# An encoder layer on one core: index queries stacked as soon as they are stored, adaLN weight loads held until the first stack has landed, adaLN sums placed behind each unit's evacuation

## The chip, the core and the metric

The kernel runs on one core of one Trainium2 chip. Its time is the device time of one execution in microseconds (us). Engines: PE (TensorE), DVE (VectorE), ACT (ScalarE), POOL (GpSimd) and SP (SyncE, which here only issues DMAs); ACT issues DMAs too. Each engine runs its own instructions in order and waits on semaphores for the others.

## The reference, cut to what matters

One layer, sequence 1024, model width 1024, float32. The adaLN modulation `mod` has 6 x 1024 numbers; the first two sixths are needed before the input projection, the other four only behind it.

```python
mod = cond @ w_ada[l] + b_ada[l]
sh1, sc1, g1, sh2, sc2, g2 = [m[:, None, :] for m in jnp.split(mod, 6, axis=-1)]
h = rms_norm(x, norm1_g[l]) * (1.0 + sc1) + sh1
z = h @ w_in[l]
za, zq, zk, zv, zqi, zki, zwi, zc, zdq, zdk, zdv = jnp.split(z, offs, axis=-1)
yb = dsa_mixer(zq, zk, zv, zqi, zki, zwi, ...)   # score = sum_h wi_h * relu(qi_h . ki), top 256 keys
...
x = x + g1 * (y @ w_out[l])
h = rms_norm(x, norm2_g[l]) * (1.0 + sc2) + sh2
x = x + g2 * conv_glu(h, ...)
```

## The kernel before

Every product of PE is made from two parts of each operand, a rounded high part (`w_hi`, made by ACT in `hi(n)`) and the rest (`w_lo`, made by POOL in `lo(n)`). A weight matrix is cut into **units** of 128 output columns by 1024 inputs (512 KB). The input projection is units 0 to 18 (`N_IN = 19`); units 0 to 3 are made first, interleaved, in `first_units`. Then PE runs `gemm(n)` for n = 4 to 18, one after the other: eight steps of six matmuls each (128x512). `gemm(n)` waits for `w_lo` of its unit. There are two slots of `w_raw`, `w_hi` and `w_lo`, used in turn.

Index scores: units 0 and 1 give the index queries `qi`. ACT evacuates them (`evac`), stores both parts into DRAM (`store_index_queries`, four DMAs of 512 KB, semaphore `qi_stored`) and reads them back in another layout, a **stack** for one block of 128 queries: `stack_queries(b)`, three DMAs of 128 KB into `qi_st`, semaphore `qi_loaded[b % 2]`, which has 48 when the three have landed. From unit 5 (`DOT_UNIT`) to unit 14 PE makes one index product `dot(i)` after each step of a unit, 80 in all (line 1904). ACT applies relu to it (`relus`, line 794, four products at a call, two calls a unit), and DVE adds it to `score` (lines 1330 and 1333). Four PSUM banks hold the products, so `dot(i)` waits until product i - 4 has been added. The last product of a unit is its eighth.

The rest of adaLN: columns 16 to 47 of `mod` (each 128 numbers) go two by two, a **pair** n for each unit n = 3 to 18, through two buffers `w_ada1`:

- SP loads columns c and c + 1 (line 506, 512 KB each), where column c waits until column c - 2, which used the same buffer, has been summed (`ada_rest_summed`);
- POOL multiplies each by `cond` (`ada_products(n)`, line 607);
- ACT sums each over its row (`ada_sums(n)`, line 856, semaphore `ada_rest_summed`).

What stands in which order is written out by hand in one loop over n on each engine. In iteration n SP loads unit n + 2 and then pair n. POOL makes `lo(n + 1)`, for n below 7 the low part of a query or key unit (`query_key_lo(n)`), then `ada_products(n)`, and in n = 14 two, in n = 16 four steps of the pooling mixer behind them (lines 581 to 588). ACT makes `hi(n + 1)`, a first call of `relus`, DMAs, `ada_sums(n - 1)`, a second call of `relus`, and `evac(n)` (line 843), which waits for the end of `gemm(n)` (for n of 4, 5 and 6 a second copy `qk_hi`, line 848, follows). In iteration 15 four, and in 16 two copies `v_evac` (line 810) come behind `evac`; PE's transposes for them (line 1912) stand between units 15 and 16, and 16 and 17. Ahead of the loop ACT copies the index keys (line 875), and SP waits for units 0 and 1 (`unit_done`) before it starts on pair 3.

Of the kernel before, what the change touches and what calls it, by code (L numbers as in the profile page):

```python
# [55 lines left out]
TOP_BLOCKS = range(2, NBLK)  # L56
# [21 lines left out]
def build(nc, a, out):  # L78
    with ExitStack() as ctx:
# [152 lines left out]
        def r(ap):  # L232
            return ap.bitcast(F32R)
# [50 lines left out]
        unit_done = sem("unit_done")  # L284
# [4 lines left out]
        qi_stored = sem("qi_stored")  # L289
        qi_loaded = [sem(f"qi_loaded_{i}") for i in range(2)]  # L290
# [103 lines left out]
        N_FIRST = 4  # L394
# [12 lines left out]
        ADA_UNIT = 3  # L407
# [41 lines left out]
        def _(sp):  # L449
# [40 lines left out]
                load_ada(i)  # L490
            load(4)
            load(5)
            sp.wait_ge(unit_done, 2)
            for n in range(ADA_UNIT, N_IN):
                if n >= N_FIRST:
                    load(n + 2)
                if n == U_A + 2:
                    sp.wait_ge(bias_row_stored, 16)
                    sp.wait_ge(v_out, 4)
                    sp.dma_start(swa_bias_in[:], bass.AP(tensor=f_dram, offset=HEADS * (S + P), ap=[[1, P], [S + P, HEADS], [1, 2 * P]])).then_inc(swa_table_loaded, 16)  # L500
                    sp.wait_ge(dots_done, len(DOTS))
                    sp.dma_start(pool_w[:], a["pool_w"]).then_inc(pool_w_loaded, 16)
                for c in (16 + 2 * (n - ADA_UNIT), 17 + 2 * (n - ADA_UNIT)):
                    if c >= 18:
                        sp.wait_ge(ada_rest_summed, c - 17)
                    sp.dma_start(w_ada1[:, c % 2], wa[:, c]).then_inc(ada_w_rest[c % 2], 16)
# [55 lines left out]
        def _(pool):  # L562
# [5 lines left out]
            def lo(n):  # L568
                hi_t, lo_t = w_of(n)
                raw = w_raw[:, n % 2]  # L570
                pool.wait_ge(w_hi_ready, n + 1)
                if n == U_KIWI:
                    raw, hi_t, lo_t = raw[:, :, 64:], hi_t[:, :, 64:], hi_t[:, :, 64:]
                pool.tensor_tensor(r(lo_t), raw, hi_t, ALU.subtract).then_inc(w_lo_ready, 1)  # L574
# [27 lines left out]
            def ada_products(n):  # L602

                for c in (16 + 2 * (n - ADA_UNIT), 17 + 2 * (n - ADA_UNIT)):
                    pool.wait_ge(ada_w_rest[c % 2], 16 * (n - ADA_UNIT + 1))
                    t = w_ada1[:, c % 2]
                    pool.tensor_tensor(t, t, cond[:], ALU.mult).then_inc(ada_weighted, 1)  # L607
# [5 lines left out]
                    pool.wait_ge(qk_stored, 32 * (n - U_Q))  # L613
                pool.tensor_tensor(qk_lo[:], qk_f[:], qk_hi[:], ALU.subtract).then_inc(qk_lo_ready, 1)

            ada_products(ADA_UNIT)
            query_key_lo(U_Q)
            for n in range(N_FIRST, N_IN):
                if n == U_C:

                    pool.wait_ge(norm_lo, N1)
                    pool.memset(zc[0][:, 0:16], 0.0).then_inc(pool_padded, 1)
                    pool.memset(zc[1][:, 0:16], 0.0).then_inc(pool_padded, 1)
                lo(n + 1)
                if n < U_V:
                    query_key_lo(n)
                if n < N_IN - 1:
                    ada_products(n)
                if n >= U_POOL:
                    pool.wait_ge(w_lo_ready, n + 2)  # L630
                if n == U_POOL:
                    pool.wait_ge(unit_out, U_C + 2)
                    pool.wait_ge(dots_done, len(DOTS))
                    pool.wait_ge(pool_padded, 2)
                    doubled(zc[0], 1, win_a, 0)
                    doubled(win_a, 2, win_b, 64)
                    pool.sem_inc(pool_summed, 1)
                elif n == U_POOL + 2:
                    pool.wait_ge(pool_scaled, 2)
                    pool_out(0, 0, win_a)  # L640
                    pool_out(0, 64, win_b)
                elif n == U_POOL + 3:
                    doubled(zc[1], 1, win_a, 0)
                    doubled(win_a, 2, win_b, 0)
                elif n == U_POOL + 4:
                    doubled(win_b, 4, win_a, 0)
                    doubled(win_a, 8, win_b, 64)
                    pool.sem_inc(pool_summed, 1)
# [33 lines left out]
            for h in range(2):  # L682
# [16 lines left out]
                for j in range(2):  # L699
                    n = nb + N_OUT + j  # L700
                    pool.wait_ge(w_hi_ready, n + 1)
                    pool.tensor_tensor(r(up_lo[j][:]), w_raw[:, n % 2], up_hi[:, j], ALU.subtract).then_inc(w_lo_ready, 1)
                for g, nf, nu, nd, f0 in group_bases(h):
                    F = 2 + NF * h + f0
                    if (h, g) == (0, 2):
                        late_masked_bias(FIRST_LATE)
                        for f in range(nf):
                            for j in range(2):
                                late_masked_bias(FIRST_LATE + 2 * f + j + 1)
                                n = nu + 2 * f + j + 2  # L710
# [19 lines left out]
        def _(act):  # L730
# [81 lines left out]
            def stack_queries(b):  # L812

                for j, part in enumerate((0, 1, 0)):
                    act.dma_start(qi_st[IDX_DIM * j:IDX_DIM * j + IDX_DIM, b % 2],
                                  qi_dram.ap()[part].rearrange("h d s -> d h s")[:, :, P * b:P * b + P]
                                  ).then_inc(qi_loaded[b % 2], 16)

            def evac(n):
                act.wait_ge(unit_done, n + 1)  # L820
                src = ps[:, bank_of(n):bank_of(n) + 2].rearrange("p b c -> p (b c)")
                f = ACT.Copy
                if n == U_KIWI:
                    dst, src = kiwi_lo[:], src[64:]
                elif n < U_KIWI:
                    dst = r(qi_hi[:, n])
                elif n < U_V:
                    if n > U_Q:
                        act.wait_ge(qk_lo_ready, n - U_Q)
                    dst = qk_f[:]  # L830
                elif n < U_C:
                    dst = stage[n - U_V][:]
                elif n < U_DQ:
                    dst = zc[n - U_C][:, 16:]
                elif n < U_DK:
                    dst = dq[:, n - U_DQ]
                elif n == U_DK:
                    dst = dk[:]
                elif n == U_DV:
                    dst = stage[2][:]  # L840
                else:
                    dst, f = za_t[:, n - U_A], ACT.Gelu_apprx_tanh
                act.activation(dst, src, f).then_inc(unit_out, 1)
                if U_Q <= n < U_V:
                    act.wait_ge(unit_out, n + 1)
                    if n > U_Q:
                        act.wait_ge(qk_stored, 32 * (n - U_Q))
                    act.activation(r(qk_hi[:]), qk_f[:], ACT.Copy).then_inc(qk_hi_ready, 1)


            def ada_sums(n):

                for c in (16 + 2 * (n - ADA_UNIT), 17 + 2 * (n - ADA_UNIT)):
                    act.wait_ge(ada_weighted, c - 15)
                    t = w_ada1[:, c % 2]
                    act.activation(t, t, ACT.Copy, accum_out=ada[:, c:c + 1]).then_inc(ada_rest_summed, 1)
# [16 lines left out]
            act.wait_ge(kiwi_summed, 1)  # L873
            for j in range(2):
                act.activation(r(ki_st[IDX_DIM * j:IDX_DIM * j + IDX_DIM]), kiwi[0:IDX_DIM], ACT.Copy).then_inc(ki_hi_ready, 1)

            for n in range(N_FIRST, N_IN):
                if n > N_FIRST:
                    hi(n + 1)
                step = n - DOT_UNIT  # L880
                if 0 <= step < DOT_STEPS:
                    relus(2 * step)
                if U_Q < n <= U_V:
                    act.wait_ge(qk_lo_ready, n - U_Q)
                    for part, t in enumerate((qk_hi, qk_lo)):
                        act.dma_start(qk_dram.ap()[part, 2 * (n - 1 - U_Q):2 * (n - U_Q)].rearrange("h d s -> (h d) s"),
                                      t[:]).then_inc(qk_stored, 16)
                if U_V + 1 <= n < U_V + 1 + HEADS:
                    act.wait_ge(qk_stored, 128)
                    for part in range(2):  # L890
                        act.dma_start(k_st[HD * part:HD * part + HD, n - U_V - 1],
                                      qk_dram.ap()[part, HEADS + n - U_V - 1]).then_inc(k_loaded, 16)
                ada_sums(n - 1)
                if n == N_FIRST:
                    act.wait_ge(qi_stored, 64)
                    for b in TOP_BLOCKS[:2]:
                        stack_queries(b)
                if n == U_POOL + 2:
                    act.wait_ge(pool_summed, 1)
                    pool_scale(0, win_a, 2)  # L900
                    pool_scale(64, win_b, 4)
                if 0 <= step < DOT_STEPS:
                    relus(2 * step + 1)
                evac(n)
                if n == U_A:
                    for g in range(4):
                        v_evac(g)
                if n == U_A + 1:
                    for g in range(4, 6):
                        v_evac(g)  # L910
# [1429 lines left out]
```

## Time and profile before

| | us |
|---|---|
| median of three runs | 1280.93 (1280.34 to 1284.77) |
| the profiled execution, its own time | 1289.74 |
| its span (first to last instruction) | 1288.0 |
| PE busy | 1214.2 (94%) |
| PE weight load busy | 1003.6 (78%) |
| DVE busy | 711.4 (55%) |
| POOL busy | 629.1 (49%) |
| ACT busy | 577.6 (45%) |

The profiled execution is one execution with the profiler on, and it is 8.8 us longer than the median; 1.7 us of its time lie outside its span. Times in the rows are microseconds from the start of the span. A busy share is an average over stages: the input projection's units 4 to 18 lie between about 82 and 281 us, and only this stretch is touched by the change.

### The profile page before, as it was taken

What the parts mean: (1) busy time and instruction counts of PE and PEld (TensorE: products, weight loads), DVE (VectorE), ACT (ScalarE), POOL (GpSimd) and SP (SyncE); (2) the same over time, 40 slices, a digit from 0 to 9 for tenths busy, and PEclk for the clock granted to TensorE, in tenths of its full rate; (3) what the DMA queues carried; (4) which work ended last, traced back from release to release, by engine and by line L of the source; (5) the groups of instructions that cost most, each with busy time, mean ns of one, the idle gap of its engine ahead of it and who ended that gap; (6) DMA issues with size and microseconds to landing.
All of it is one profiled execution on the core that took longest, in us unless ns stands there. A gap on an engine that the chain in (4) does not pass through costs nothing.

```text
span 1288.0 us, 17115 instructions
## 1 busy us (share of the span) xinstructions
PE 1214.2 (94%) x5722; PEld 1003.6 (78%) x5722; DVE 711.4 (55%) x1407; ACT 577.6 (45%) x993; POOL 629.1 (49%) x317
## 2 busy tenths in 40 slices
PE   2797999997999999999999999999999999999997
PEld 1685788875788888888878887888888888888876
DVE  6852778896766798889993434443511112211224
ACT  4244666545663444224421677452544234422443
POOL 1144665793304255445554655434355445544554
PEclk9998999996799999999999999999999999999998
DMA  8456664450112222332224443424222222222234
GB/s 314 156 213 188 209 173 150 154 155 23 50 67 81 82 82 98 98 115 95 93 89 140 134 136 130 147 66 147 82 98 98 98 98 98 97 89 94 96 101 144
DMA packets 58664, 153.91 MB, mean 119 GB/s; under 512 B 6601, under 2 KB 20297, under 8 KB 58609
## 3 DMA queue, kind: packets, MB, share of 16 engines
q1 hardware_dynamic: 47472, 135.12, 31.6%
q10 hardware_dynamic: 11136, 18.09, 4.5%
q8 instruction: 30, 0.49, 0.2%
q14 instruction: 26, 0.20, 0.1%
HBM read 142.66 MB, written 10.52 MB: 119 GB/s over the span
## 4 chain that ended last, share of the span: by engine, by line
PE 44%; issue 24%; POOL 15%; DVE 11%; ACT 3%; DMA 2%; POOLq 0%; ACTq 0%; SPq 0%; DVEq 0%
PE ps L1880 10%; PE ps L1881 10%; PE ps L1883 10%; POOL w_lo L565 10%; DVE unread L1350 4%; POOL act_lo L724 3%; PE ps L2171 2%; PE ps L1904 1%; PE ps L1859 1%; PE ps L1860 1%; PE ps L2150 1%; PE ps L2160 1%; DMA qi_st<-qi_dram 1%; PE ps L1976 1%; PE ps L1864 1%
## 5 line engine op out<-in xcount | busy, mean ns | idle before, releaser
L565 POOL TENSOR_TENSOR w_lo<-w_raw,w_hi 128x1024 fp32r<-128x1024 f32 x148 | 355.0, 2399 | 436.3 <-ACT w_hi L736 436.3
L1880 PE MATMUL ps<-h_hi,w_hi 128*128 128x512 f32 x896 | 355.2, 396 | 0.3 <-POOL w_lo L574 0.3
L1881 PE MATMUL ps<-h_lo,w_hi 128*128 128x512 f32 x896 | 350.4, 391 | 0.0
L1883 PE MATMUL ps<-h_hi,w_lo 128*128 128x512 f32 x896 | 331.5, 390 | 0.0
L736 ACT ACTIVATE w_hi<-w_raw 128x1024 fp32r<-128x1024 f32 x148 | 156.8, 1059 | 335.7 <-PE ps L1883 328.0
L1883 PEld LDWEIGHTS ps<-h_hi,w_lo 128*128 128x128 f32 x896 | 168.5, 188 | 36.0
L1880 PEld LDWEIGHTS ps<-h_hi,w_hi 128*128 128x128 f32 x896 | 169.1, 189 | 35.2 <-POOL w_lo L574 0.7
L1881 PEld LDWEIGHTS ps<-h_lo,w_hi 128*128 128x128 f32 x896 | 169.2, 189 | 32.5
L1752 DVE SCALAR_TENSOR_TENSOR ps<-conv_in,conv_w,ps 128x512 f32<-128x512 f32 x44 | 33.2, 754 | 207.7 <-ACT ps L1148 207.7
L1880 PE MATMUL ps<-act_hi,w_hi 128*128 128x512 f32 x352 | 140.2, 398 | 5.0 <-POOL act_lo L724 2.6
L1883 PE MATMUL ps<-act_hi,w_lo 128*128 128x512 f32 x352 | 137.4, 390 | 0.0
L1881 PE MATMUL ps<-act_lo,w_hi 128*128 128x512 f32 x352 | 137.3, 390 | 0.0
L1700 DVE SCALAR_TENSOR_TENSOR x<-ps,mod,x 128x512 f32<-128x512 f32 (+1 forms) x64 | 48.0, 750 | 159.4 <-PE ps L1883 159.2
L1350 DVE TENSOR_SCALAR_CACHE_REDUCE unread<-score,trial 128x640 uint8<-128x640 f32 (+1 forms) x124 | 130.5, 1076 | 2.2
L607 POOL TENSOR_TENSOR w_ada<-w_ada,cond 128x1024 f32<-128x1024 f32 x32 | 76.6, 2404 | 45.0 <-DMA w_ada<-in_w_ada 44.8
L1880 PEld LDWEIGHTS ps<-act_hi,w_hi 128*128 128x128 f32 x352 | 66.3, 188 | 20.5 <-POOL act_lo L724 5.1
L1883 PEld LDWEIGHTS ps<-act_hi,w_lo 128*128 128x128 f32 x352 | 66.2, 188 | 14.0
L1881 PEld LDWEIGHTS ps<-act_lo,w_hi 128*128 128x128 f32 x352 | 66.3, 188 | 12.5
L1333 DVE SCALAR_TENSOR_TENSOR score<-ps,wis,score 128x512 f32<-128x512 f32 (+3 forms) x70 | 46.0, 657 | 31.6 <-ACT ps L794 27.3
L724 POOL TENSOR_TENSOR act_lo<-act_f,act_hi 128x512 f32 x38 | 49.7, 1308 | 26.3 <-ACT act_hi L1160 26.1
L794 ACT ACTIVATE ps<-ps 128x512 f32<-128x512 f32 (+3 forms) x80 | 39.2, 502 | 43.8 <-PE ps L1904 43.7
L1155 ACT ACTIVATE conv_t<-ps 128x512 f32<-128x512 f32 x44 | 26.4, 599 | 70.6 <-DVE ps L1756 70.6
(255 smaller groups left out, 1862.9 us busy)
## 6 DMA issues: line engine op xcount, KB each, us to landing
w_raw<-in_w SPq DMA_DIRECT2D x173, 512.0 KB, 3.3
w_ada<-in_w_ada SPq DMA_DIRECT2D x48, 512.0 KB, 4.2
x_sb<-in_x SPq DMA_DIRECT2D x4, 1024.0 KB, 9.7
q_st<-qk_dram SPq DMA_DIRECT2D x32, 128.0 KB, 4.1
out<-fin_o ACTq DMA_DIRECT2D x16, 256.0 KB, 2.1
qi_st<-qi_dram ACTq DMA_DIRECT2D x18, 128.0 KB, 6.2
qk_dram<-qk_hi ACTq DMA_DIRECT2D x4, 512.0 KB, 2.7
qk_dram<-qk_lo ACTq DMA_DIRECT2D x4, 512.0 KB, 3.7
```

The lines of the kernel that those rows point to most:

```text
L565: pool.tensor_tensor(r(w_lo[:, slot]), w_raw[:, slot], w_hi[:, slot], ALU.subtract).then_inc(w_lo_ready, 1)
L607: pool.tensor_tensor(t, t, cond[:], ALU.mult).then_inc(ada_weighted, 1)
L724: pool.tensor_tensor(r(act_lo[:, u + 2 * i]), act_f[:, u], act_hi[:, u + 2 * i], ALU.subtract).then_inc(act_lo_ready, 1)
L736: act.activation(r(w_hi[:, slot]), w_raw[:, slot], ACT.Copy).then_inc(w_hi_ready, 1)
L794: act.activation(ps[:, 4 + i % 4, 0:n], ps[:, 4 + i % 4, 0:n], ACT.Relu, scale=IDX_DIM ** -0.5).then_inc(relu_ready, 1)
L1333: dve.scalar_tensor_tensor(out=dst, in0=ps[:, 4 + i % 4, 0:n], scalar=wgt, in1=dst, op0=ALU.mult, op1=ALU.add).then_inc(scores_added, 1)
L1350: dve.tensor_scalar(unread[:, b % 2, 0:P * (b + 1)], sc_of(b), limit, None, op, ALU.add, accum_out=found[:, b - HB:b - HB + 1]).then_inc(k ...
L1700: dve.scalar_tensor_tensor(out=o, in0=ps[:, bank], scalar=gate, in1=o, op0=ALU.mult, op1=ALU.add).then_inc(residual_added, 1)
L1752: dve.scalar_tensor_tensor(out=ps[:, u], in0=conv_in[:, u, 1:HALF + 1], scalar=conv_w[:, w_row, 1:2], in1=ps[:, u], op0=ALU.mult, op1=ALU. ...
L1880: pe.matmul(ps[:, bank], r(hi_t[:, kk]), r(xh(kk)), start=(i == 0), stop=False)
L1881: pe.matmul(ps[:, bank], r(hi_t[:, kk]), r(xl(kk)), start=False, stop=False)
L1883: mm = pe.matmul(ps[:, bank], r(lo_t[:, kk]), r(xh(kk)), start=False, stop=last_k)
```

## The change

SP issues the weights of unit 6 ahead of pair 3, and pair 3 waits until the first stack has landed (`qi_loaded[0]` at 48) where it waited for units 0 and 1. ACT issues the first two stacks right after the index keys are copied and the stores have landed; they stood behind `ada_sums(3)`. POOL makes `ada_products(3)` behind `lo(5)`, where it stood ahead of `query_key_lo(3)`. ACT makes `ada_sums(n - 1)` behind `evac(n)`, where it stood ahead of the second call of `relus`. Buffers, instructions and their number stay as they are.

```diff
@@ SP
             load(4)
             load(5)
-            sp.wait_ge(unit_done, 2)
+            load(N_FIRST + 2)
+            sp.wait_ge(qi_loaded[0], 48)
             for n in range(ADA_UNIT, N_IN):
-                if n >= N_FIRST:
+                if n > N_FIRST:
                     load(n + 2)
@@ POOL
-            ada_products(ADA_UNIT)
             query_key_lo(U_Q)
             for n in range(N_FIRST, N_IN):
...
                 lo(n + 1)
+                if n == N_FIRST:
+                    ada_products(ADA_UNIT)
                 if n < U_V:
                     query_key_lo(n)
@@ ACT
+            act.wait_ge(qi_stored, 64)
+            for b in TOP_BLOCKS[:2]:
+                stack_queries(b)
 
             for n in range(N_FIRST, N_IN):
...
-                ada_sums(n - 1)
-                if n == N_FIRST:
-                    act.wait_ge(qi_stored, 64)
-                    for b in TOP_BLOCKS[:2]:
-                        stack_queries(b)
...
                 evac(n)
+                ada_sums(n - 1)
                 if n == U_A:
                     for g in range(4):
                         v_evac(g)
```

ACT's instructions from iteration 12 into iteration 13 of its loop, before: `dq` and `dk` are the evacuations of units 12 and 13, `w_hi` is `hi`, `w_ada` are the sums of a pair, `ps` are relus.

```order
L843 ACTIVATE dq<-ps 128x1024
L743 ACTIVATE w_hi<-w_raw 128x1024
L794 ACTIVATE ps<-ps 128x512 x4
L856 ACTIVATE w_ada_115,ada<-w_ada_115 128x1024 x2
L794 ACTIVATE ps<-ps 128x512 x4
L843 ACTIVATE dk<-ps 128x1024
```

The same place with the change:

```order
L845 ACTIVATE dq<-ps 128x1024
L858 ACTIVATE w_ada_115,ada<-w_ada_115 128x1024 x2
L745 ACTIVATE w_hi<-w_raw 128x1024
L796 ACTIVATE ps<-ps 128x512 x8
L845 ACTIVATE dk<-ps 128x1024
```

The two sums went from the middle of a unit to behind the next evacuation, ahead of `hi` and of all eight relus.

POOL's instructions from the low part of unit 4 (`w_first`) on, before: `qk_lo` is `query_key_lo`, `w_lo` the low part of unit 5 and then of unit 6, `w_ada` the products of a pair.

```order
L574 TENSOR_TENSOR w_first_110<-w_raw,w_first_110 128x1024
L607 TENSOR_TENSOR w_ada_115<-w_ada_115,cond 128x1024 x2
L614 TENSOR_TENSOR qk_lo<-qk_f,qk_hi 128x1024
L574 TENSOR_TENSOR w_lo<-w_raw,w_hi 128x1024
L614 TENSOR_TENSOR qk_lo<-qk_f,qk_hi 128x1024
L607 TENSOR_TENSOR w_ada_115<-w_ada_115,cond 128x1024 x2
```

The same place with the change:

```order
L575 TENSOR_TENSOR w_first_110<-w_raw,w_first_110 128x1024
L615 TENSOR_TENSOR qk_lo<-qk_f,qk_hi 128x1024
L575 TENSOR_TENSOR w_lo<-w_raw,w_hi 128x1024
L608 TENSOR_TENSOR w_ada_115<-w_ada_115,cond 128x1024 x2
L615 TENSOR_TENSOR qk_lo<-qk_f,qk_hi 128x1024
L608 TENSOR_TENSOR w_ada_115<-w_ada_115,cond 128x1024 x2
L575 TENSOR_TENSOR w_lo<-w_raw,w_hi 128x1024
```

The products of pairs 3 and 4 now both stand between the low parts of units 5 and 6.

## Rows read from the trace of the kernel before

**Rows 1.** Waits of PE, 60 to 420 us: who waited, total us, times, longest.

```profile
PE ps L1904 <- DMA qi_st<-qi_dram: 9.2, 1, 9.2
```

**Rows 2.** Windows: length, busy us (instructions) by engine, granted PE clock, DMA share, GB/s.

```profile
106.00:108.00 2.00, 2.00 (x6) 1.61 (x6) 0.62 (x1) 0.47 (x1) 2.00 (x2) 0.50 0.00 0
...
120.00:282.00 162.00, 161.12 (x725) 131.62 (x723) 129.01 (x341) 95.69 (x162) 114.47 (x53) 1.00 0.54 167
```

**Rows 3.** Timeline around the first stack: start, length, engine, line, what, idle before.

```profile
86.77 2.12 ACT L875 ACTIVATE ki_st<-kiwi 32x1024 fp32r<-32x1024 f32 x2
...
94.07 1.01 ACTq L815 DMA_DIRECT2D qi_st<-qi_dram  x2
94.10 1.37 SPq L506 DMA_DIRECT2D w_ada<-in_w_ada  x2
...
95.12 2.77 ACTq L815 DMA_DIRECT2D qi_st<-qi_dram  x4
...
105.72 0.66 PE L1904 MATMUL ps<-ki_st,qi_st 96*128 96x384 f32 x1 [9.24 <-DMA qi_st<-qi_dram]
...
111.11 0.34 PE L1904 MATMUL ps<-ki_st,qi_st 96*128 96x384 f32 x1
...
118.88 0.34 PE L1904 MATMUL ps<-ki_st,qi_st 96*128 96x384 f32 x1
```

**Rows 4.** Landings: index stores 82.7, 83.1; stack issues 95.1; 119.3 to 120.1; key store 92.4.

```profile
DMA to landing us min/median/max: 9.6/10.3/11.0
DMA to landing us min/median/max: 10.5/10.5/10.5
DMA to landing us min/median/max: 4.9/5.0/6.4
qk_dram<-qk_lo ACTq DMA_DIRECT2D x1, 512.0 KB, 4.1
```

**Rows 5.** Line 506, its 32 loads of adaLN columns, issue to landing.

```profile
DMA to landing us min/median/max: 3.1/4.2/8.1
```

**Rows 6.** Timeline, pair 12: first sum, evacuation 13, low part 15, unit 14's last relu.

```profile
215.92 1.05 ACT L856 ACTIVATE w_ada<-w_ada 128x1024 f32<-128x1024 f32 x1
...
222.37 1.02 ACT L843 ACTIVATE dk<-ps 128x1024 f32<-128x1024 f32 x1
223.28 1.06 ACT L743 ACTIVATE w_hi<-w_raw 128x1024 fp32r<-128x1024 f32 x1
...
225.59 2.40 POOL L574 TENSOR_TENSOR w_lo<-w_raw,w_hi 128x1024 fp32r<-128x1024 f32 x1
...
234.78 0.58 ACT L794 ACTIVATE ps<-ps 128x512 f32<-128x512 f32 x1 [1.03 <-PE ps L1904]
```

**Rows 7.** Timeline, pair 9: first sum, and the low part of unit 12.

```profile
178.93 1.06 ACT L856 ACTIVATE w_ada<-w_ada 128x1024 f32<-128x1024 f32 x1 [0.96 <-issue]
...
189.78 2.40 POOL L574 TENSOR_TENSOR w_lo<-w_raw,w_hi 128x1024 fp32r<-128x1024 f32 x1
```

**Rows 8.** Timeline: first sum of pair 13, evacuation 14, low part and start of unit 16.

```profile
228.82 1.05 ACT L856 ACTIVATE w_ada<-w_ada 128x1024 f32<-128x1024 f32 x1
...
235.28 1.02 ACT L843 ACTIVATE stage<-ps 128x1024 f32<-128x1024 f32 x1
...
242.58 2.40 POOL L574 TENSOR_TENSOR w_lo<-w_raw,w_hi 128x1024 fp32r<-128x1024 f32 x1 [0.18 <-POOL win_b L581]
...
247.66 0.47 PE L1880 MATMUL ps<-h_hi,w_hi 128*128 128x512 f32 x1
```

**Rows 9.** Timeline: first sum of pair 15, evacuation 16, low part and start of unit 18.

```profile
249.46 1.10 ACT L856 ACTIVATE w_ada<-w_ada 128x1024 f32<-128x1024 f32 x1
...
258.85 1.03 ACT L843 ACTIVATE za_t<-ps 128x1024 f32<-128x1024 f32 x1 [5.19 <-PE ps L1883]
...
264.73 2.60 POOL L574 TENSOR_TENSOR w_lo<-w_raw,w_hi 128x1024 fp32r<-128x1024 f32 x1
...
270.44 0.39 PE L1880 MATMUL ps<-h_hi,w_hi 128*128 128x512 f32 x1
```

## The prediction

> **What bounds the kernel now.** I read the windows by stage first, to see which engine is full where; then the waits of PE; then the timeline and the landings of the DMAs around the one long wait; then, pair by pair, how far each low part of a unit's weights is ahead of the unit that needs it. From 120 to 282 us PE is busy for 161.1 of 162.0 us at full clock [rows 2]: units 6 to 18 stand back to back and PE sets the time. Whatever makes one of these units start late is paid in full. The one long wait of PE is ahead of them: index product 0 waits 9.2 us for the first stack [rows 1, 3]. Behind it the granted clock is at 0.50, the 1.2 GHz level [rows 2]. The two steps from 105.72 to 111.11 us take 5.4 us, the five from there to 118.88 take 1.55 each [rows 3], so the slow clock costs another 2.3. That wait and its clock, 11.5 us, are the most that an earlier stack can bring.
>
> **Part 1, the stack.** Its first transfer was issued at 94.07 [rows 3]. The last index store, issued at 83.08, took 11.0 us to land [rows 4], which is 94.08. So it was the stores that the stack waited for, and being issued earlier on ACT would bring nothing by itself. What makes the stores land earlier is that two of three 512 KB loads on SP's queue no longer stand before them. Bounds for the last store: 4.1 us from issue to landing, as a 512 KB store with nothing ahead [rows 4], hence 87.2, and 94.1 as before. ACT itself is free at 88.9 [rows 3]. I take 89.5, nearer to the quiet row. The third transfer of the stack is issued 1.05 later [rows 3] and lands in 4.9 to 6.4 when it does not share with adaLN loads, against 10.5 [rows 4]: with 6.4 that is 97.0. Product 0 then goes at 97.0, half a microsecond behind the step ahead of it. 8.7 of the 9.2 us are gone.
>
> **Part 2, the held loads.** The pair 3 loads now start at 97.0. On ACT their sums stand ahead of `hi(6)` and of the first relus, and product 4 waits until product 0 has gone through relu and addition. What is queued behind the sums is therefore PE itself. The first load lands after the median 4.2, the second, 0.4 later in issue and beside the second stack and the key stores, after 6.1, between median and maximum [rows 5]: 101.2 and 103.5. Each product is one POOL instruction of the size of a low part, 2.4 us [rows 6]: done at 103.6 and 106.0. Second sum 1.05, `hi(6)` 1.06 [rows 6]: 108.1. Relu and addition of 384 columns, estimated at 0.6 each from ACT's 1.05 for 1024: 109.4. PE reaches product 4 at 97.0 + 4 x 1.55 = 103.2, so it waits 6.2 us there, and I let the slow clock cost its 2.3 again. Product 7 falls at 109.4 + 3 x 1.55 + 2.3 = 116.4, against 118.88. On POOL the key part of unit 4, the products of pair 4 (loads issued at 104.9 and 107.1 when the sums free the buffers, landed at 109.1 and 111.3) and the low part of unit 6 follow: 116.3. Unit 6 starts at 116.5 in place of 119.0: **a lead of 2.5 us**. With quiet loads and a store landing at ACT's 88.9 the lead is 6.3; with the stores as late as before it is -4. Both ends go into the range.
>
> **Part 3, sums behind the evacuation.** The sums of pair n - 1 free the buffers for the loads of pair n; the products of pair n stand on POOL ahead of the low part of unit n + 2. So moving the sums moves four things behind them: SP's two loads, POOL's two products, the low part, and PE's unit. In the old place the chain from first sum to the end of the low part takes 215.92 to 227.99, 12.1 us [rows 6]; beside key loads 178.93 to 192.18, 13.25 [rows 7]. These are its two bounds; the loads will now be issued clear of the key loads, so I take 12.1.
>
> Unit 15 as the example. The sums would start at 223.28, behind evacuation 13, and not at 215.92: 7.4 later. The low part of unit 15 ended at 227.99; PE could start unit 15 at 234.5, 0.3 ahead of the last relu of unit 14 [rows 6]. Room 6.5, so unit 15 starts 0.9 late, or 0.7 where unit 14 was 0.2 late itself. A unit that starts late gives room to the next, so about every second one waits. The same step for units 7 to 15 (units last 12.0 to 13.2; units 5, 6, 8 and 10 have 1.35 of stack issue ahead of their evacuation, 5 and 6 also a second copy) gives 3.0, 0, 1.8, 0.2, 1.6, 0.7, 0.7, 0.2 and 0.7, together **8.9**.
>
> Unit 16: the sums go from 228.82 to 236.2 (0.91 behind evacuation 14), 7.4 later. Its low part ended at 244.98, behind two pooling steps, with 2.7 of room before 247.66 [rows 8]. 4.7 late, of which unit 15's wait has paid 0.7: **4.0**. The four copies `v_evac` behind the sums come 2.1 later, which this wait hides; without it they would cost PE's transposes about 2.
>
> Unit 18: the sums go from 249.46 to 259.8, 10.3 later, since they stood far ahead of evacuation 16. Four pooling steps stand between the products and this low part, which ended at 267.33 with 3.1 of room [rows 9]. **7.2 late.**
>
> Behind unit 18 the last sums push ACT's gate copies by 2.1. There ACT waits for DVE's softmax anyway; I cost this at nothing, at 2.1 if that cover is gone. A slow clock behind the 7.2 us wait would add up to 2.3; I leave it for the range.
>
> **Sum.** -2.5 + 8.9 + 4.0 + 7.2 = +17.6 us. Against the profiled execution's 1289.7 that is 1307.3. That execution is 8.8 above the median of the runs; the change is a difference, so I forecast 1280.9 + 17.6 = 1298.5. The bounds of lead and chain give +13.8 (lead 6.3) to +24.5 (chain 13.25): 1295 to 1305.
>
> The Trainium skill ("DMA: Bandwidth & Descriptors", section "Anatomy of one DMA — SWDGE (gpsimd) path") gives a DMA as about 2.0 us plus its bytes at 436 GB/s, fitted for DMAs issued from GpSimd; 512 KB would be 3.2 us, an estimate. The quickest load here took 3.1, the median 4.2 [rows 5], so the trace agrees for a load that is alone and not for the pairs. By the rule both loads of a pair land in 3.2, the chain is 11.6, and the sum would be about +15.
>
> **The rivals.**
>
> *The chain is shorter.* Both loads of a pair land at the minimum 3.1 [rows 5], the products go back to back, the chain is 11.0 to 11.5, and the lead is the upper 6.3. Then most units up to 15 start in time, but the two late ones still wait: +7.6 to +11, 1288 to 1292. For it: the minimum is there. Against it: POOL waits for the second load of nearly every pair, since the weights of a unit are loaded right behind.
>
> *No lead.* The stores land at 94 as before, because it is their own four transfers that take the time. Product 0 goes at 101.5, then the same wait for the sums: lead -4, +24, 1305. For it: the stores took 9.6 and 11.0. Against it: a store with nothing ahead took 4.1 [rows 4].
>
> *Faster: the lead holds.* Product 4 does not wait, the full 11.5 us stay, and the low parts come in time. It decides at the chain: with the whole lead the kernel breaks even where the chain from sum to low part falls to about 10.5 us, and gains 0.5% at 8. That would be 1275; with no wait left at all, 1269.4. No row comes near: the shortest is 12.1.
>
> *Longer.* Chain 13.25 and the slow clock behind each longer wait: +25 to +28, 1306 to 1309.
>
> **How the numbers follow.** The forecast (1295 to 1305) has a chance of 0.62, the shorter chain 0.20, no lead 0.08, longer 0.06, faster 0.04. The predicted time is 1298.5. Below 1287 lie the gain and part of the shorter chain, above 1307 most of "longer": about 0.15 are left out of the range 1287 to 1307. 0.5% is 6.4 us, about what a measurement of this kernel can tell from no change. Slower by more than that: the forecast, no lead, longer, and three fifths of the shorter chain, 0.88. Within it: the rest of the shorter chain, 0.08. Faster: 0.04.
>
> **What would show it.** In the profile after: product 0 waits under 1 us for the stack; product 4 of unit 5 waits some 6 us for a score; unit 6 starts near 116.5. PE then has waits for `w_lo` that it did not have: some 1 to 3 us at every second unit from 7 on, about 5 between units 15 and 16 beyond the transposes, about 7 ahead of unit 18. The loads of a pair are issued 2 us behind an evacuation and POOL stands idle before its products. Unit 18 ends some 17 us later than at 281. The prediction is wrong if PE's units 7 to 18 stay back to back, if the stack still lands at 101 or later, or if the stage behind unit 18 gives the lateness back.

## The result and the profile after

| | before | with the change |
|---|---|---|
| median, us | 1282.85 (1280.34 to 1287.97, 4 runs) | 1306.18 (1304.30 to 1315.96, 4 runs) |
| the profiled execution, its own time | 1289.74 | 1306.3 |
| its span | 1288.0 | 1304.5 |

The ratio, estimated from all the runs, is 1.0192, 95% interval 1.0131 to 1.0253 (the quotient of the medians is 1.0182): the change makes the kernel slower, by 23.3 us between the medians. The forecast was +17.6, to 1298.5; the time is 7.7 above it, beyond the 1295 to 1305 of its bounds and just inside the outer range of 1287 to 1307.

The two profiled executions differ by only 16.6 us, because the one of before lost time in a later stage, which the change hardly touches: from the end of unit 18 to the end of the span it took 1005.9 us (1288.0 - 282.12) against 997.7 (1304.5 - 306.76). In all the kernels profiled below this stretch takes 997 to 1008 us, whatever was edited. So kernels are compared here by the end of unit 18, where PE begins on the transposes that follow it after a wait of 0.47. Timelines of PE, before and then with the change (start, length, engine, line, what, idle before):

```profile
282.59 1.09 PE L1946 MATMUL ps<-ident,za_t 128*128 128x128 f32 x8 [0.47 <-ACT za_t L843]
```

```profile
307.23 1.09 PE L1947 MATMUL ps<-ident,za_t 128*128 128x128 f32 x8 [0.47 <-ACT za_t L845]
```

Unit 18 ends at 282.12 before and at 306.76 after, 24.6 us later. That is the loss, and all of it has to be found ahead of this point.

**The early stack.** Timeline of the changed kernel, the rows that answer to [rows 3]:

```profile
90.52 2.84 ACTq L817 DMA_DIRECT2D qi_st<-qi_dram  x6
...
94.10 12.33 SPq L507 DMA_DIRECT2D w_ada<-in_w_ada  x4
...
97.16 0.34 PE L1905 MATMUL ps<-ki_st,qi_st 96*128 96x384 f32 x1
...
100.16 4.73 POOL L608 TENSOR_TENSOR w_ada<-w_ada,cond 128x1024 f32<-128x1024 f32 x2 [6.98 <-DMA w_ada<-in_w_ada]
...
104.92 1.06 ACT L858 ACTIVATE w_ada<-w_ada 128x1024 f32<-128x1024 f32 x1 [1.17 <-POOL w_ada L608]
...
105.98 1.04 ACT L745 ACTIVATE w_hi<-w_raw 128x1024 fp32r<-128x1024 f32 x1
106.93 0.47 ACT L796 ACTIVATE ps<-ps 128x384 f32<-128x384 f32 x1
...
108.17 0.69 PE L1905 MATMUL ps<-ki_st,qi_st 96*128 96x384 f32 x1 [4.64 <-DVE score L1331]
...
114.89 0.34 PE L1905 MATMUL ps<-ki_st,qi_st 96*128 96x384 f32 x1
```

The stack is issued at 90.52. It has landed by 94.10, when SP is let go, and product 0 does not wait at all. Then the pair 3 loads land (100.2), and the second sum, `hi(6)` and the first relu stand one behind the other on ACT (104.92, 105.98, 106.93) while PE waits 4.64 us at product 4. Product 7 is at 114.89 where it was at 118.88 [rows 3]: a lead of 4.0 us, with 0.8 against it already at the start of unit 4 (83.26 against 82.42; in the twelve profiles here it lies between 82.0 and 83.3, edited or not).

**The units behind it.** Waits of PE from 60 to 310 us, which answer to [rows 1] (who waited for whom, total us, times, longest):

```profile
PE ps L1881 <- POOL w_lo L575: 17.5, 7, 7.0
PE ps L1905 <- DVE score L1331: 5.5, 2, 4.6
PE ps L1913 <- ACT v L812: 2.4, 1, 2.4
```

The 9.2 us for the stack are gone, and 17.5 us for the low parts have come. Timeline of PE, its waits in units 7 to 18 one by one:

```profile
132.93 0.80 PE L1881 MATMUL ps<-h_hi,w_hi 128*128 128x512 f32 x1 [3.63 <-POOL w_lo L575]
...
162.09 0.50 PE L1881 MATMUL ps<-h_hi,w_hi 128*128 128x512 f32 x1 [2.17 <-POOL w_lo L575]
...
189.91 0.50 PE L1881 MATMUL ps<-h_hi,w_hi 128*128 128x512 f32 x1 [1.03 <-POOL w_lo L575]
...
217.20 0.50 PE L1881 MATMUL ps<-h_hi,w_hi 128*128 128x512 f32 x1 [1.33 <-POOL w_lo L575]
...
243.51 0.50 PE L1881 MATMUL ps<-h_hi,w_hi 128*128 128x512 f32 x1 [0.23 <-POOL w_lo L575]
...
258.36 0.66 PE L1913 MATMUL ps<-ident,stage 128*128 128x128 f32 x4 [2.36 <-ACT v L812]
261.21 0.80 PE L1881 MATMUL ps<-h_hi,w_hi 128*128 128x512 f32 x1 [2.19 <-POOL w_lo L575]
...
293.36 0.80 PE L1881 MATMUL ps<-h_hi,w_hi 128*128 128x512 f32 x1 [6.96 <-POOL w_lo L575]
```

They are the starts of units 7, 9, 11, 13, 15, 16 (two waits) and 18: every second unit, then the two late ones. The chain behind one of them, pair 15 to unit 18, which answers to [rows 9]; timeline:

```profile
274.67 1.03 ACT L845 ACTIVATE za_t<-ps 128x1024 f32<-128x1024 f32 x1 [11.97 <-PE ps L1884]
275.72 1.06 ACT L858 ACTIVATE w_ada<-w_ada 128x1024 f32<-128x1024 f32 x1
...
276.90 1.37 SPq L507 DMA_DIRECT2D w_ada<-in_w_ada  x2
...
280.16 2.40 POOL L608 TENSOR_TENSOR w_ada<-w_ada,cond 128x1024 f32<-128x1024 f32 x1 [11.97 <-DMA w_ada<-in_w_ada]
...
290.97 2.34 POOL L575 TENSOR_TENSOR w_lo<-w_raw,w_hi 128x1024 fp32r<-128x1024 f32 x1
```

Read it downward: evacuation 16, the sums behind it, the loads that they let go, a POOL that has stood idle for 12 us and makes the products, then (from 285.5, not shown) the four pooling steps, and the low part. The low part ends at 293.3, 17.6 us behind the first sum; unit 17, which began with evacuation 16, has ended at 286.4.

**The clock.** Windows from the start of unit 6 to the end of unit 18, before and then with the change (length, busy us and instructions of PE, PEld, DVE, ACT, POOL, granted PE clock, DMA share, GB/s); under the second, stretches behind the waits at units 7, 9, 16, 18, 11 and 13:

```profile
119.05:282.12 163.07, 162.19 (x729) 132.40 (x728) 129.37 (x341) 96.28 (x163) 114.59 (x53) 1.00 0.54 168
```

```profile
115.07:306.76 191.69, 170.89 (x729) 137.24 (x728) 126.94 (x341) 96.14 (x163) 112.38 (x53) 0.95 0.44 141
...
133.00:136.00 3.00, 3.00 (x7) 2.44 (x8) 2.83 (x9) 2.92 (x5) 2.35 (x1) 0.50 0.34 98
164.00:167.00 3.00, 3.00 (x9) 2.32 (x8) 0.75 (x1) 1.86 (x4) 0.15 (x1) 0.50 0.73 225
262.00:266.00 4.00, 4.00 (x11) 3.12 (x10) 3.79 (x14) 0.69 (x1) 4.00 (x3) 0.50 0.35 131
294.00:296.00 2.00, 2.00 (x6) 1.63 (x5) 0.00 (x0) 0.00 (x0) 2.00 (x2) 0.50 0.79 260
...
190.00:193.00 3.00, 3.00 (x13) 2.46 (x14) 2.42 (x8) 2.72 (x4) 0.00 (x0) 1.00 0.44 131
217.00:220.00 3.00, 2.80 (x12) 2.33 (x13) 2.58 (x10) 3.00 (x6) 0.15 (x1) 1.00 0.16 53
```

These two windows settle the account. PE runs the same 729 matmuls in both. It is idle for 0.9 us before (163.07 - 162.19) and 20.8 after: **19.9 us of new waits**. It is busy for 162.2 before and 170.9 after: **8.7 us more for the same matmuls**. Behind four of the waits the clock stood at 0.50, the 1.2 GHz level, while PE worked for some 3 to 5 us. By the granted clock of windows of half a microsecond that is 7.5 of the 8.7 (1.7, 1.7, 2.4 and 1.7 behind units 7, 9, 16 and 18; an estimate, PE's busy time in each window times what its clock lacks of 1.00). The other 1.2 are not accounted for one by one; the first matmul behind a wait takes longer at full clock too (0.50 at 189.91 and 217.20, where most take 0.40). With the lead, -4.0 + 19.9 + 8.7 = 24.6.

### The profile page after: what moved, and what is told of

Same layout as the page of the kernel before. It is cut to its first block, busy times and chain, and to the rows that moved or that the text cites. A ratio compares the mean times of both kernels' runs of the same rounds, so it can differ in the third digit from the quotient of the medians.

```text
span 1304.5 us, 17115 instructions
## 1 busy us (share of the span) xinstructions
PE 1212.4 (93%) x5722; PEld 996.9 (76%) x5722; DVE 713.1 (55%) x1407; ACT 576.7 (44%) x993; POOL 628.1 (48%) x317
## 4 chain that ended last, share of the span: by engine, by line
PE 38%; issue 25%; POOL 17%; DVE 10%; DMA 5%; ACT 4%; POOLq 0%; ACTq 0%; SPq 0%; DVEq 0%
POOL w_lo L566 9%; PE ps L1881 9%; PE ps L1882 9%; PE ps L1884 8%; DVE unread L1351 4%; POOL act_lo L726 3%; DMA w_ada<-in_w_ada 3%; PE ps L2172 2%; POOL w_ada L608 2%; POOL w_lo L575 1%; PE ps L1860 1%; PE ps L1861 1%; ACT w_ada L858 1%; PE ps L2161 1%; PE ps L2151 1%
## 5 line engine op out<-in xcount | busy, mean ns | idle before, releaser
L1881 PE MATMUL ps<-h_hi,w_hi 128*128 128x512 f32 x896 | 358.6, 400 | 17.6 <-POOL w_lo L575 17.5
L1881 PEld LDWEIGHTS ps<-h_hi,w_hi 128*128 128x128 f32 x896 | 170.9, 191 | 55.3 <-POOL w_lo L575 20.3
```

What stands on the lines that cost most here:

```text
L1881: pe.matmul(ps[:, bank], r(hi_t[:, kk]), r(xh(kk)), start=(i == 0), stop=False)
```

## The experiments

Two theories stood against each other at first. *The chain*: a later sum makes two loads, two products and a low part late, and PE waits for it. *ACT's order or the held loads*: PE waits because `hi` and the relus stand behind the sums, or because pair 3 started late and every pair inherits that. Later runs ask what held up the first stack, and what the slow clock costs. The kernel before had medians of 1282.85 to 1284.36 beside these runs, and the ratios are to those. Each diff is against the kernel that its expectation names first.

| kernel | median, us | ratio to before (95%) | unit 18 ends | PE waits for `w_lo`, us |
|---|---|---|---|---|
| before | 1282.85 | | 282.1 | 0.3 |
| the change | 1306.18 | 1.0192 (1.0131 to 1.0253) | 306.8 | 17.5 |
| sums_mid | 1281.06 | 0.9986 (0.9966 to 1.0005) | 278.5 | 0.3 |
| sums_behind_only | 1311.45 | 1.0234 (1.0188 to 1.0279) | 309.9 | 18.0 |
| products_behind_lo | 1300.06 | 1.0122 (1.0086 to 1.0158) | 296.9 | 0 |
| pairs_13_15_mid | 1301.34 | 1.0116 (1.0063 to 1.0169) | 292.1 | 9.1 |
| hi_ahead | 1318.28 | 1.0263 (1.0220 to 1.0307) | 315.9 | 27.0 |
| stack_ahead_only | 1275.77 | 0.9935 (0.9912 to 0.9958) | 274.5 | 0 |
| filled_waits | 1305.80 | 1.0174 (1.0123 to 1.0224) | 303.5 | 6.7 and fillers |
| late_low_parts | 1306.37 | 1.0183 (1.0133 to 1.0233) | 303.1 | 15.1 |
| pair_4_held | 1277.01 | 0.9960 (0.9935 to 0.9986) | 273.0 | 0.3 |
| pairs_one_unit_later | 1275.41 | 0.9932 (0.9907 to 0.9956) | 273.2 | 2.1 |

**sums_mid**: the fourth edit undone from unit 5 on.

```diff
+                if n > N_FIRST:
+                    ada_sums(n - 1)
                 if n == U_POOL + 2:
...
                 evac(n)
-                ada_sums(n - 1)
+                if n == N_FIRST:
+                    ada_sums(n - 1)
```

> The change with the sums of pairs 4 to 17 put back into the middle of the unit; sums(3) stay behind evac(4), and the stack, the held loads and the products of pair 3 stay as changed. Chain theory (a later sum makes two loads, two products and a low part late, and PE waits for it): PE's waits for w_lo after unit 6 go from 17.5 us to under 1, the 4.6 us wait of index product 4 stays, unit 18 ends 3 to 5 us earlier than in the kernel before: 1277 to 1280. Rival, held loads (pair 3 starts late, every pair behind it inherits that): the waits stay, 1295 to 1306.

The waits for `w_lo` fell to 0.3, and unit 18 ended 3.6 us ahead of the kernel before; the held loads were there as in the change. Its median, 1281.06, is 1.8 below before, which the interval does not tell from no change. Product 4 waited 5.5. So the loss is the fourth edit's, and the other three together, with `sums(3)` behind evacuation 4, bring little.

**sums_behind_only**: the fourth edit alone, from unit 5 on.

```diff
                 if n == N_FIRST:
+                    ada_sums(n - 1)
                     act.wait_ge(qi_stored, 64)
...
                 evac(n)
+                if n > N_FIRST:
+                    ada_sums(n - 1)
```

> The kernel before with one edit: the sums of pairs 4 to 17 behind the unit's evacuation. Chain theory: the same waits as with the whole change, some 19 us at units 7, 9, 11, 13, 16 and 18, and the half clock behind the longer ones, some 7 us, without a lead from the stack: 1283 + 26 = 1309, 1305 to 1312. Rival, held loads: nothing is held here, so 1283 and no waits.

1311.45, with 18.0 us of waits for `w_lo` and half clock behind those at units 7, 16 and 18. Nothing is held in this kernel, so the rival of the held loads is out.

**products_behind_lo**: the order on POOL, so that no low part stands behind loads.

```diff
                 lo(n + 1)
                 if n == N_FIRST:
-                    ada_products(ADA_UNIT)
+                    ada_products(n - 1)
                 if n < U_V:
                     query_key_lo(n)
-                if n < N_IN - 1:
-                    ada_products(n)
+                if n > N_FIRST:
+                    ada_products(n - 1)
```

> The whole change, with POOL's products of pair n moved from ahead of the low part of unit n + 2 to behind it; ACT's order is the changed one, w_hi and the relus come 2.1 us later as before. Chain theory: the low part no longer stands behind loads, so the waits for w_lo and the half clock behind them go: 1277 to 1280. Rival, ACT's order (PE waits because hi and the relus stand behind the sums): no change, 1306.

The waits for `w_lo` went to 0, which the chain theory says, but the time fell to 1300 only. The timeline of this kernel shows why:

```profile
119.54 4.67 POOL L608 TENSOR_TENSOR w_ada<-w_ada,cond 128x1024 f32<-128x1024 f32 x2
121.94 1.06 ACT L858 ACTIVATE w_ada<-w_ada 128x1024 f32<-128x1024 f32 x1 [4.84 <-POOL w_ada L608]
...
126.24 2.03 ACT L796 ACTIVATE ps<-ps 128x512 f32<-128x512 f32 x4
...
127.73 0.79 PE L1905 MATMUL ps<-ki_st,qi_st 96*128 96x512 f32 x1 [6.78 <-DVE score L1331]
```

Later products made the sums of pair 4 late, ACT stood 4.84 us in front of them, and the relus queued behind them kept PE from product 12 for 6.78 us, and from product 20 for another 6.33. From unit 8 to 15 PE then had no wait. I had looked at the low parts alone and not at what else stands behind the sums.

**pairs_13_15_mid**: two pairs of fourteen put back.

```diff
+                if n in (14, 16):
+                    ada_sums(n - 1)
                 if n == U_POOL + 2:
...
-                ada_sums(n - 1)
+                if n not in (14, 16):
+                    ada_sums(n - 1)
```

> The whole change, with the sums of pairs 13 and 15 alone back in the middle of their units. Chain theory: of PE's waits those for the low parts of units 16 (2.2) and 18 (7.0) go, and the half clock behind each (2.4 and 1.7); the waits at units 7 to 13 and the 2.4 us for the copies v stay: 1306 - 13 = 1293, 1290 to 1295. Rival, held loads or ACT's order: two of 14 places, so 1303 to 1306.

The waits at units 16 and 18 are gone and the one for the copies `v`, 2.36, stays. Unit 18 ends at 292.1, 14.7 earlier than with the change (13 expected). The median of its five runs, 1301.3 (1294.1 to 1308.8), shows only 4.8 of that; its profiled execution took 1007.7 us behind unit 18, 10 more than with the change. In 3.9 of these PE waits longer for `swa_pt` (5.93 against 2.03), and ACT stands idle for 2.66 ahead of it until POOL has finished a pair of adaLN products; what the rest is stays open. So the times, which lie between the two answers, do not decide here; the waits and the ends of unit 18 do.

**hi_ahead**: `hi` of the next unit ahead of the sums.

```diff
                     hi(n + 1)
+                    ada_sums(n - 2)
...
                 evac(n)
-                ada_sums(n - 1)
+                if n == N_IN - 1:
+                    ada_sums(n - 1)
```

> The whole change, with each pair of sums one step further back on ACT: behind hi of the next unit, ahead of its relus. Chain theory: w_hi comes 2.1 us earlier and the sums 1.1 later, so the low parts are later still: waits for w_lo about 1 us longer at each of five or six places, 1306 to 1313. Rival, ACT's order (late hi is what PE waits for): most of the 17.5 us goes, 1285 to 1290.

`w_hi` came earlier, the sums about 1 us later behind the evacuation, and PE waited 27.0 us for `w_lo` in place of 17.5. A late `hi` is not what PE waits for. At 1318 the loss is larger than I expected.

**stack_ahead_only**: the kernel before, the stack alone moved.

```diff
+                if n == N_FIRST:
+                    act.wait_ge(qi_stored, 64)
+                    for b in TOP_BLOCKS[:2]:
+                        stack_queries(b)
                 ada_sums(n - 1)
-                if n == N_FIRST:
-                    act.wait_ge(qi_stored, 64)
-                    for b in TOP_BLOCKS[:2]:
-                        stack_queries(b)
```

> The kernel before with one edit: the first two stacks issued on ACT ahead of sums(3), nothing held. If the stores are late because SP's loads stand before them (the prediction's part 1): the stores still land near 94, product 0 still goes near 105, and the time is that of before, 1281 to 1285. Rival, the stack was late because of its place on ACT: product 0 goes at 97 to 98 and the time is 1270 to 1276.

A miss, and by its ratio the best of the single edits: product 0 at 98.61, 0.9935 of before. The stores landed as late as ever (the last took 10.9 us), so the prediction's reading of them was right, and the stack was issued no earlier than before, at 94.26; but the stack's own six transfers landed in 3.2 us (median) where the last four had taken 8.9.

**pair_4_held**: the stack stays behind the sums, and SP waits.

```diff
+                if n == N_FIRST:
+                    sp.wait_ge(qi_loaded[0], 48)
                 for c in (16 + 2 * (n - ADA_UNIT), 17 + 2 * (n - ADA_UNIT)):
```

> The kernel before with one edit: SP waits for the first stack (qi_loaded[0] at 48) ahead of the loads of pair 4, and so of unit 7. The stack stays behind sums(3) on ACT, issued at 94 to 98 as before. If what kept the stack from landing were the three loads that SP issues beside it as soon as sums(3) are done: product 0 goes at 99 to 100 in place of 105.7 and the time is 1276 to 1279. If it was its place on ACT, or the stores, in some other way: product 0 stays at 105 and the time at 1282 to 1285.

Product 0 at 98.69, 0.9960 of before. Landings of what was issued at 95.1 to 98 in the kernel before, and at 94.2 to 98 in this one (size of each, median us to landing):

```profile
qi_st<-qi_dram ACTq DMA_DIRECT2D x4, 128.0 KB, 8.9
w_ada<-in_w_ada SPq DMA_DIRECT2D x1, 512.0 KB, 8.1
w_raw<-in_w SPq DMA_DIRECT2D x1, 512.0 KB, 9.9
```

```profile
qi_st<-qi_dram ACTq DMA_DIRECT2D x6, 128.0 KB, 3.2
```

So it was neither its place on ACT as such nor the stores alone: `sums(3)`, ahead of the stack, freed the buffers, and SP at once issued 1.5 MB beside it. From the first issue of the stack to product 0 it took some 11.6 us before, and some 4.3 in this kernel and in stack_ahead_only. The Trainium skill ("DMA: Bandwidth & Descriptors", section "Issuing engines are not separate DMA queues") says that DMAs started by different engines run on the same 16 DMA engines and interleave; the trace agrees, with 8.9 us beside SP's loads and 3.2 without.

**filled_waits**: PE kept at work in its waits.

```diff
+                filler = {8: 14, 10: 8, 17: 7, 19: 27}.get(ready, 0) if beside_unit else 0
+                if filler:
+                    pe.wait_ge(w_hi_ready, ready)
...
+                    for _ in range(filler):
+                        pe.matmul(ps[:, bank], r(hi_t[:, 0]), r(xh(0)), start=True, stop=True)
                 pe.wait_ge(w_lo_ready, ready)
```

> The whole change, with spare matmuls (128x512, products that the unit's first matmul overwrites) ahead of PE's wait for w_lo at units 7 (14), 9 (8), 16 (7) and 18 (27), a little shorter than each wait. The waits as such stay. If the half clock behind the waits is a cost of its own: it stays at 1.0 there and the time falls by 6 to 8 us, to 1298 to 1300. If the missing 7 us are longer waits and not the clock: 1306 to 1308.

Behind the waits at units 7, 9 and 18 the clock stayed at 1.00, but it fell to 0.50 at 187 (unit 11, a wait of 1.82 there) and at 258 to 262 (behind the wait for `v`, which has no filler). The stretch of units 6 to 18 became only 2.4 us shorter (189.3 against 191.7), and the median did not move, so the times do not tell the two answers apart. By the same estimate from the windows the half clock cost 3.4 us there in place of 7.5. Of the 4.1 that this gave back, 2.1 went into longer waits at units 11, 13 and 15 (4.7 us in place of 2.6), and why those grew was not separated.

**late_low_parts**: waits of a chosen length, in the kernel before.

```diff
+                for _ in range({9: 3, 11: 3, 13: 5, 15: 4}.get(n, 0)):
+                    plink(pool.tensor_tensor(r(lo_t), raw, hi_t, ALU.subtract))
                 pool.tensor_tensor(r(lo_t), raw, hi_t, ALU.subtract).then_inc(w_lo_ready, 1)
```

> The kernel before, with the low part of units 9, 11, 13 and 15 made 4, 4, 6 and 5 times over on POOL (3, 3, 5 and 4 more instructions of 2.4 us). The low part of a unit ends 4.4 to 6.5 us before it is needed, so PE should wait 1.3, 2.8, 7.5 and 3.1 us there. If a wait beyond some 2 us brings the half clock whatever makes PE wait, there are three stretches at 0.5 of some 3 to 4 us, and the time is 1283 + 14.7 + 5 to 6 = 1303. If the half clock came from what the adaLN loads do: 1297 or 1298.

PE waited 1.49, 2.74, 7.02 and 3.52 us. Windows behind these waits, and over units 6 to 18:

```profile
119.40:303.11 183.71, 167.92 (x729) 136.00 (x727) 127.54 (x341) 96.69 (x163) 149.15 (x68) 0.96 0.47 149
...
160.00:163.00 3.00, 2.93 (x13) 2.42 (x14) 2.31 (x8) 2.47 (x3) 3.00 (x3) 1.00 0.77 224
189.00:192.00 3.00, 3.00 (x8) 2.29 (x8) 0.75 (x1) 0.58 (x1) 3.00 (x2) 0.52 0.50 171
222.00:226.00 4.00, 3.74 (x9) 3.00 (x10) 0.00 (x0) 0.34 (x1) 4.00 (x3) 0.50 0.38 134
254.00:257.00 3.00, 3.00 (x8) 2.32 (x9) 2.83 (x11) 0.81 (x1) 3.00 (x2) 0.50 0.53 172
```

The same 729 matmuls took 5.7 us more (167.9 against 162.2) over three stretches of half clock, 1.9 each, and there is none behind the wait of 1.49. Here adaLN's order is that of before, and the half clock again stands right behind PE's longer waits. The repeats push POOL's products, and with them the adaLN loads, back too; but in filled_waits the loads were as late as with the change, and the clock stayed at 1.00 behind the waits at units 7, 9 and 18 once PE was at work in them. Together the two runs leave PE's waits as what the clock follows. The median of two runs, 1306.4, is 3 above the expected 1303.

**pairs_one_unit_later**: both costs taken away. Every pair goes one unit later on SP, POOL and ACT, with the sums in the middle of the unit again. POOL is as in products_behind_lo; ACT and SP:

```diff
+                if n > N_FIRST:
+                    ada_sums(n - 2)
                 if n == U_POOL + 2:
...
                 evac(n)
-                ada_sums(n - 1)
...
+            ada_sums(N_IN - 2)
...
@@ SP
-                if n > N_FIRST:
-                    load(n + 2)
+                if ADA_UNIT < n < N_IN - 1:
+                    load(n + 3)
-                if n == U_A + 2:
+                if n == U_A + 1:
```

> The whole change (early stack, held loads), but every pair one unit later on SP, POOL and ACT, with the sums in the middle of the unit: sums(n - 2) where the kernel before has sums(n - 1), products(n - 1) behind the low part of unit n + 1, the sums of pair 17 behind unit 18. If the costs of the change are the relus that stand behind sums(3) and the chain behind the late sums: product 4 waits under 1 us, no wait for w_lo over 1 us, unit 6 starts at 109 to 111 and unit 18 ends 8 to 10 us earlier than in the kernel before: 1272 to 1275. If holding the loads costs something else: the waits come back at other places, 1280 or more.

Product 4 no longer waits, and unit 18 ends 8.9 us earlier than before: 0.9932. One wait for `w_lo` is above what I expected, 1.94 at unit 6, whose low part stands on POOL behind the products of pair 3 and the key part of unit 4. With stack_ahead_only it has the lowest ratio here; those two cannot be told apart, and the interval of pair_4_held, whose unit 18 ends as early (273.0), overlaps with both.

## Why the prediction was right or wrong

**Direction and mechanism: right.** The chain from sums to low part is what PE waits for (sums_mid, sums_behind_only and hi_ahead show it from three sides). From first sum to the end of the low part it took 11.6 to 13.4 us at units 7 to 15, about the two bounds of 12.1 and 13.25. Behind unit 18 the last sums were costed at nothing, and that held too: PE waits 1.5 us more for the gate copies (2.7 against 1.2), but no longer 1.2 for the logits, and reaches the transposes behind its wait for `swa_pt` 12.2 us after unit 18 in place of 12.0.

**The waits: right in sum and nearly in each place.** Units 7 to 15 were to cost 8.9 and cost 8.4, unit 16 4.0 and 4.6 (2.36 for the copies `v`, then 2.19), unit 18 7.2 and 7.0. Every second unit waits, as forecast. Not foreseen was 0.9 us at product 12 of unit 6, whose relus stand behind sums and `hi`.

**The step that failed** is the last of part 3: "A slow clock behind the 7.2 us wait would add up to 2.3; I leave it for the range." It looked at one wait of the four behind which the clock then fell, and put it at nothing in the sum. The same matmuls took 8.7 us more, some 7.5 of it (the estimate above) at half clock behind units 7, 9, 16 and 18, and late_low_parts shows the term by itself, 1.9 us for each of the waits of 2.74, 7.02 and 3.52. Part 1 had costed that clock at 2.3 behind the wait for the stack, and part 2 had charged it again at product 4; it should have stood behind the longer of the new waits too. The rival "longer" held it at +25 to +28, with a chance of 0.06, because I had tied it to a chain of 13.25 everywhere, which did not come. Waits as forecast and the clock on top is the case that came.

**The lead: right in kind, 1.5 us too small.** Forecast 2.5, measured 4.0. That product 0 came at 97.16, where 97.0 was forecast, is luck: the forecast let it wait half a microsecond for a stack that lands at 97.0, but the stack had landed by 94.10, and 97.16 is PE's own pace. So pair 3 started 2.9 us earlier than forecast. Its loads then took 6.0 and 6.8 and not 4.2 and 6.1, and of the 2.9 some 1.1 were left at the second sum (104.92 in place of 106.0). The wait at product 4 was 4.6 and not 6.2.

**The sum of the misses.** At the end of unit 18 the forecast of +17.6 was 7.0 too low: +8.7 for the clock, -1.5 for the lead, -0.2 for the waits. The 7.7 between the forecast and the median is made of other parts: 5.7 is 23.3 - 17.6, and 2.0 is the kernel before, whose median of 1280.9 became 1282.85 with a fourth execution.

**A reason that was wrong.** Part 1 said that "being issued earlier on ACT would bring nothing by itself". stack_ahead_only brought most of the stack's gain that way and pair_4_held brought it by holding SP. The stores did keep the stack until 94, as read; what then kept it from landing for some 7 us more (11.6 in place of 4.3 from issue to product 0) were the loads that `sums(3)` let go. Two of them stand in [rows 3], one line below the stack's first transfers, at 94.10; the weights of unit 7 followed at 95.51. Part 1 had a price for sharing, but misread it: the stack reads of 4.9 to 6.4, taken as free of adaLN loads, were issued at 119.3 beside an adaLN load (issued at about 116, 6.8 us to landing) and the weights of unit 8; with no load of SP's beside them six took 2.8 in the median (the changed kernel). The row for a store "with nothing ahead", 4.1, had another store issued 0.36 us ahead of it. The holding of pair 3 does speed the stores (6.5 us for the last, in place of 11.0), but it puts the sums in front of the relus, and that costs 4.6 us and the slow clock again.

**The other rivals.** A shorter chain and no lead did not come. *Faster* needed a chain under 10.5 us; the shortest here was 11.6.

## What to carry to other kernels

An instruction that frees a buffer is the start of a chain: before moving it, follow the loads that it lets go, what computes on them, and what stands behind that in each engine's queue, the other way round too (what those loads will run beside). Price the longer new waits of PE with the slow clock behind them, once per wait, from a row that has one (here all beyond 2.5 us had one and none up to 1.5). And when the likely moves have each other's costs in them, try them singly: here one of the four edits, alone and close to its form in the change (stack_ahead_only), was worth 0.65%, and the four together lost 1.9%.

## What was not expected of the hardware

Waits of nearly the same length left different clocks. In stack_ahead_only and pair_4_held PE waited 1.88 us for the stack at the same place, and then ran at 0.59 from 99 to 103 in the one and at 1.00 in the other; windows of the two kernels:

```profile
99.00:103.00 4.00, 4.00 (x13) 3.21 (x12) 0.00 (x0) 3.97 (x7) 1.19 (x1) 0.59 0.88 243
```

```profile
99.00:103.00 4.00, 4.00 (x20) 3.32 (x19) 1.43 (x3) 3.10 (x5) 2.99 (x2) 1.00 0.90 311
```

13 matmuls against 20 in the same four microseconds. In units 5 to 18 of the twelve profiles no wait up to 1.5 us was followed by half clock, all beyond 2.5 were, and between these two it went either way (1.82 was at unit 11 of filled_waits, 2.34 was not at unit 11 of pairs_13_15_mid). Nor does the fall always come at once: behind the wait that ended at 162.09 in the changed kernel the clock was still at 1.00 for some 1.5 us, until about 163.6.
